# Gate/up weights of experts 8 to 27 in one 8 MB transfer each, with the residual reordered at a stride of eight

## The chip, the cores and the metric

The kernel runs on one core of a Trainium2 chip. The metric is device time in microseconds (us) of one execution; the time given for a kernel is the median of several. Beside it stands one profiled execution, whose trace gives all durations here. Engines: TensorE (PE in the rows; PEld are its weight loads), VectorE (DVE), ScalarE (ACT), GpSimd (POOL), SyncE (SP). SP issues nearly all transfers; they run on 16 DMA engines, which write 128 partitions of on-chip memory.

## The reference

One decoder block over 256 tokens of width 1024, all in float32: a norm, attention of two kinds, a projection added to the input (the sum is called x1), then a mixture of 32 experts, of which each token uses its top four, and a last norm. What the change touches is the mixture:

```python
gu = xb @ w_gate_up[e] + b_gate_up[e]          # 1024 -> 2048, 8 MB of weights an expert
gate = jnp.minimum(gu[:, :D_FF], SWIGLU_LIMIT)
up = jnp.clip(gu[:, D_FF:], -SWIGLU_LIMIT, SWIGLU_LIMIT)
act = (up + 1.0) * (gate * jax.nn.sigmoid(SWIGLU_ALPHA * gate))
y = (act @ w_down[e] + b_down[e]) * g[:, None]  # 1024 -> 1024, 4 MB of weights an expert
```

The weights of all 32 experts, 403 MB, are read once from HBM whatever the router chooses.

## The kernel before

After the attention (up to about 146 us) the experts run in order, two to a pair: the even expert is half 0, the odd one half 1. For each expert TensorE multiplies the gathered tokens by the gate/up weights (`times_gate_up`, L973, 64 matmuls of 512 columns), then adds the last expert's result into the sums of the tokens (`combine`, L949), turns the activation (L646), and multiplies by the down weights (L1022 in the loop, L1044 outside it, 32 matmuls). In an odd expert the gather of the next pair's tokens (L930, 32 matmuls against x1) stands between the two. DVE and ACT make the activation, the selection and the copies out of PSUM.

The weights go through rings. `gu_ring` has 16 rows, eight for each half (the eight blocks of 128 contraction rows of one expert, 1 MB each); the down weights have one buffer of 4 MB for each half. SP issues transfers strictly in order: gate/up of an expert, down of it, then the next expert. Before each it waits until TensorE has used the rows that are overwritten (`gu_used` counts pairs of rows, `dn_used` halves of a down block).

There are two forms of load. The small form, used for experts 0 to 5 and 28 to 31, brings gate/up in four transfers of 2 MB (the first and the last experts partly in 1 MB or less) and down in two, each of 16 KB per partition; TensorE waits for each (`gu_in`). The wide form, used in SP's loop from pair `FIRST` = 3 on (experts 6 to 27), brings gate/up in two transfers of 4 MB (`load_wide`, L285: four rows, 32 KB per partition, contiguous in HBM) and down in one of 4 MB. TensorE then waits on `gu_wide` at the first and the fifth of an expert's eight rows, and SP issues each half again once its four rows are used.

For a partition to get contiguous bytes, the contraction index must be dealt to partitions in groups: partition p takes rows p*j to p*j+j-1 of a block of 128*j. With j = 2 (experts 0 to 3) x1 is read with a stride in the gather; from expert 4 on j = 4, and x1 itself is reordered once, in four steps of 512 columns, by ACT (copy to a PSUM bank, L622) and DVE (copy back with the stride, L1510), while TensorE is at the gate/up of expert 2. TensorE waits for it (`x1_turned`) before it goes on to that expert's next stage. The weight of the norm is loaded in the same order (`ffn_4`).

Of the kernel before, what the change touches and what calls it, by code (L numbers as in the profile page):

```python
# [25 lines left out]
ACT = mybir.ActivationFunctionType  # L26
# [20 lines left out]
FIRST = 3  # L47
# [4 lines left out]
def moe_block(nc, x, attn_norm_w, w_in, lq1, lk1, lq2, lk2, subln_w, w_out, ffn_norm_w, router_w, router_b,  # L52
              w_gate_up, b_gate_up, w_down, b_down, final_norm_w, out):
    ctx = ExitStack()
    with ctx:
# [3 lines left out]
        def sem(name):  # L59
            return ctx.enter_context(nc.semaphore(name))  # L60
# [18 lines left out]
        ffn_4 = prm[:, 0:KT]  # L79
# [10 lines left out]
        def part(a, n):  # L90
            return shared[:, a:a + n]
# [36 lines left out]
        sig_t = actT = part(2048, 512)  # L128
        combT = part(3328, 256)
# [20 lines left out]
        gu_wide = [sem(f"gu_wide{i}") for i in range(4)]  # L150
# [100 lines left out]
        def _(sp):  # L251
# [22 lines left out]
            gu_v4 = w_gate_up[0, :, :, :].rearrange("e (q p j) c -> p e q (j c)", p=P, j=4)  # L274
# [3 lines left out]
            def load_gu(e, half, q):  # L278
                s = 4 * half + q
                w = gu_v[:, e, q, :] if e < 4 else gu_v4[:, e, q // 2, 2 * WS * (q % 2):2 * WS * (q % 2 + 1)]  # L280
                sp.dma_start(gu_ring[:, 2 * s:2 * s + 2, :].rearrange("p j c -> p (j c)"), w).then_inc(gu_in[s], 16)

            def load_wide(e, half, q):
                r = GUN * half + 4 * q
                sp.dma_start(gu_ring[:, r:r + 4, :].rearrange("p (e j) c -> p e (j c)", e=1),  # L285
                             gu_v4[:, bass.ds(e, 1), q, :]).then_inc(gu_wide[2 * half + q], 16)
# [57 lines left out]
            gu(5)  # L344
            dn(5)

            def load_gu_half(j, e, half):
                for q in range(2):
                    sp.wait_ge(gu_used, j * GUN + (4 * half + 2 * q + 2 - GUN + EXTRA))
                    load_wide(e + half, half, q)  # L350
# [30 lines left out]
            last4 = gu_v4[:, NE - 1, 1, :].rearrange("p (j c) -> p j c", j=4)  # L381
# [81 lines left out]
        def _(act):  # L463
# [124 lines left out]
            def expert(j, half, last=False):  # L588
# [12 lines left out]
                else:  # L601
# [6 lines left out]
            act.dma_start(ffn_4.rearrange("p (q j) -> p q j", j=4),  # L608
                          ffn_norm_w.rearrange("o (q p j) -> p (o q) j", p=P, j=4)).then_inc(ffn_in, 16)
# [9 lines left out]
            for i in range(2 * TT):  # L619
                if i:  # L620
                    act.wait_ge(x1_turned, i)
                nc.scalar.activation(bank[7][:, :], xres[:, i // 2, 512 * (i % 2):512 * (i % 2 + 1)], ACT.Copy)\  # L622
                    .then_inc(x1_copied, 1)
# [18 lines left out]
        def _(pe):  # L642
# [349 lines left out]
            def gate_up(j, half, tail=False, ks=range(KT), b0=2, wide=True, late=0):  # L992
                for k in ks:
                    s = 4 * half + k // 2
                    if tail and 4 <= k < 7:
                        pe.wait_ge(gu_tail[k - 4], 16)
                    elif tail and k % 2 == 0:
                        pe.wait_ge(gu_in[s], 16 * (FIRST + 2))
                    elif late and k % 2 == 0:
                        pe.wait_ge(gu_in[s], 16 * (FIRST + late) + parts_more(s))  # L1000
                    elif late:
                        pass
                    elif wide and k % 4 == 0:
                        pe.wait_ge(gu_wide[2 * half + k // 4], j * 16 - 16 * (FIRST - 1))
                    elif not wide and k % 2 == 0:
                        pe.wait_ge(gu_in[s], j * 16 + 16 + parts_more(s))
# [102 lines left out]
            pe.wait_ge(x1_turned, 2 * TT)  # L1109
# [31 lines left out]
        def _(dve):  # L1141
# [281 lines left out]
            def keep_xg(v, w=ffn_4):  # L1423
# [84 lines left out]
            for i in range(2 * TT):  # L1508
                dve.wait_ge(x1_copied, i + 1)
                V.tensor_copy(xres[:, i // 2, 512 * (i % 2):512 * (i % 2 + 1)].rearrange("t (j p) -> t j p", j=4),  # L1510
                              bank[7][:, :].rearrange("t (p j) -> t j p", j=4)).then_inc(x1_turned, 1)
# [43 lines left out]
```

## Time and profile before

| | |
|---|---|
| median of 3 runs | 1050.72 us (1050.12 to 1052.27) |
| the profiled execution | 1050.19 us, of which the span from the first to the last instruction is 1048.5 us |
| mean granted clock of TensorE | 0.991 of full |
| busy share of the span | PE 96%, PEld 41%, DVE 22%, ACT 11%, POOL 2% |
| transfers | 423.85 MB in 28026 packets, mean 404 GB/s over the span |

Busy shares are means over the whole span; they don't say what a stage waits for. A granted clock of 1.00 is TensorE's full 2.4 GHz, 0.50 is 1.2 GHz. The duration of a merged row of the timeline runs from its first instruction's start to its last one's end, so that it can overlap the next row a little; distances between starts are free of that.

### The profile page before, as it was taken

The numbers are of one execution on the slowest core, as the hardware profiler recorded it, in microseconds if no ns is written. First come the engines' busy times: TensorE is split into PE (matmuls) and PEld (weight loads), VectorE is DVE, ScalarE is ACT, GpSimd is POOL, SyncE is SP. The second block draws the span as 40 slices with busy tenths as digits, with TensorE's granted clock in tenths as the row PEclk, the third lists the DMA queues.
The fourth block names the chain that finished last, engine by engine and source line by source line (L and its number), as shares of the span: only waits on it lengthen the run. The fifth ranks groups of instructions, "written<-read, shape, count | busy, mean of one in ns | idle before, by whom it ended". The sixth has DMA issues, their size and how long they took to land.

```text
span 1048.5 us, 11964 instructions
## 1 busy us (share of the span) xinstructions
PE 1011.5 (96%) x4953; PEld 431.2 (41%) x4953; DVE 231.4 (22%) x515; ACT 118.1 (11%) x275; POOL 21.7 (2%) x39
## 2 busy tenths in 40 slices
PE   9999999999999999999999989898998989899996
PEld 8686543434343434343434333242433333243422
DVE  4666542221111111111111111021211111021111
ACT  1143411110000000000000000000000000000001
POOL 1001400000000000000000000000000000000000
PEclk9999999999999999999999999999999999999999
DMA  9991489999999999999999999999999999999996
GB/s 324 419 387 49 197 343 421 424 428 427 435 429 431 433 429 431 431 434 433 431 430 431 434 430 431 434 430 433 431 433 434 430 430 433 428 427 426 428 423 256
DMA packets 28026, 423.85 MB, mean 404 GB/s; under 512 B 5392, under 2 KB 5408, under 8 KB 11008
## 3 DMA queue, kind: packets, MB, share of 16 engines
q1 hardware_dynamic: 25680, 422.80, 95.1%
q10 hardware_dynamic: 2320, 0.67, 0.3%
q8 instruction: 20, 0.33, 0.1%
q14 instruction: 6, 0.05, 0.0%
HBM read 422.41 MB, written 1.05 MB: 404 GB/s over the span
## 4 chain that ended last, share of the span: by engine, by line
PE 64%; DMA 28%; DVE 4%; SPq 2%; ACT 1%; issue 1%; another core or an unknown queue 0%; DVEq 0%; POOL 0%
PE psum L973 31%; DMA gu_ring<-in_w_gate_up_dram 27%; PE psum L1022 8%; PE psum L1044 5%; PE psum L930 3%; PE psum L646 3%; PE psum L804 3%; PE psum L693 3%; PE psum L669 3%; PE psum L689 1%; PE psum L675 1%; DVE mixed L1461 1%; SPq L384 1%; DVE mixed L1457 1%; DVE mixed L1459 1%
## 5 line engine op out<-in xcount | busy, mean ns | idle before, releaser
L973 PE MATMUL psum<-gu_ring,mixed 128*64 128x512 f32 x2048 | 456.9, 603 | 21.0 <-DMA gu_ring<-in_w_gate_up_dram 20.6
L973 PEld LDWEIGHTS psum<-gu_ring,mixed 128*64 128x64 f32 x2048 | 145.8, 139 | 310.8 <-issue 273.0
L1457 DVE TENSOR_SCALAR mixed<-psum 128x512 f32<-128x512 f32 x32 | 22.1, 692 | 412.2 <-PE psum L973 412.2
L1022 PE MATMUL psum<-dn_ring,mixed 128*64 128x512 f32 x352 | 78.0, 595 | 2.2 <-ACT mixed L578 2.2
L1022 PE MATMUL psum<-mixed 128*64 128x512 f32 x352 | 78.0, 595 | 0.0
L1414 DVE TENSOR_TENSOR mixed<-posm,iota 128x256 f32<-128x256 f32 x47 | 20.0, 425 | 243.4 <-PE psum L646 243.0
L596 ACT ACTIVATE mixed<-psum 128x512 f32<-128x512 f32 x30 | 17.9, 597 | 434.5 <-PE psum L973 434.5
L949 PE MATMUL psum<-mixed 64*128 64x512 f32 x256 | 63.6, 615 | 0.7 <-ACT mixed L582 0.7
L930 PE MATMUL psum<-mixed,xres 128*128 128x128 f32 x480 | 56.2, 275 | 0.0
L930 PEld LDWEIGHTS psum<-mixed,xres 128*128 128x128 f32 x480 | 55.2, 193 | 0.0
L646 PE MATMUL psum<-ident,mixed 128*128 128x128 f32 (+1 forms) x251 | 48.1, 300 | 3.4 <-DVE mixed L1343 0.5
L582 ACT ACTIVATE mixed<-psum 128x512 f32<-128x512 f32 x32 | 19.1, 597 | 272.4 <-PE psum L1022 190.0
L646 PEld LDWEIGHTS psum<-ident,mixed 128*128 128x128 f32 (+1 forms) x251 | 31.6, 178 | 43.3 <-issue 28.9
L1022 PEld LDWEIGHTS psum<-dn_ring,mixed 128*64 128x64 f32 x352 | 25.1, 137 | 50.8 <-issue 50.8
L1022 PEld LDWEIGHTS psum<-mixed 128*64 128x64 f32 x352 | 24.3, 137 | 45.3 <-issue 44.0
L949 PEld LDWEIGHTS psum<-mixed 64*128 64x128 f32 x256 | 22.0, 186 | 41.8 <-issue 40.2
L1044 PE MATMUL psum<-mixed 128*64 128x512 f32 x160 | 35.4, 595 | 0.5 <-ACT mixed L578 0.5
L1044 PE MATMUL psum<-dn_ring,mixed 128*64 128x512 f32 x160 | 35.4, 595 | 0.5
L1427 DVE TENSOR_TENSOR mixed<-psum,prm 128x512 f32<-128x512 f32 x28 | 19.4, 692 | 52.1 <-PE psum L930 52.1
L804 PE MATMUL psum<-dn_ring,mixed 128*128 128x512 f32 x64 | 29.9, 601 | 0.0
L693 PE MATMUL psum<-gu_ring 128*128 128x256 f32 x128 | 29.1, 382 | 0.0
L578 ACT ACTIVATE mixed<-psum 128x512 f32<-128x512 f32 x32 | 19.1, 597 | 87.2 <-PE psum L646 87.2
(166 smaller groups left out, 534.9 us busy)
## 6 DMA issues: line engine op xcount, KB each, us to landing
gu_ring<-in_w_gate_up_dram SPq DMA_DIRECT2D x44, 4096.0 KB, 46.4
gu_ring<-in_w_gate_up_dram SPq DMA_DIRECT2D x35, 2048.0 KB, 18.3
dn_ring<-in_w_down_dram SPq DMA_DIRECT2D x11, 4096.0 KB, 44.6
mixed<-in_w_down_dram SPq DMA_DIRECT2D x11, 4096.0 KB, 45.4
dn_ring<-in_w_down_dram SPq DMA_DIRECT2D x9, 2048.0 KB, 17.1
mixed<-in_w_down_dram SPq DMA_DIRECT2D x8, 2048.0 KB, 15.5
gu_ring<-in_w_in_dram SPq DMA_DIRECT2D x11, 1024.0 KB, 17.3
gu_ring<-in_w_gate_up_dram SPq DMA_DIRECT2D x9, 1024.0 KB, 7.9
```

The lines of the kernel that those rows point to most:

```text
L646: return nc.tensor.transpose(dst, src, ident[0:rows, 0:rows])
L669: last = mm(bank[b][:, c:c + T], w[:, P * m:P * (m + 1)], hT[:, k, :], start=(k == 0 and m % 2 == 0), stop=(k == KT - 1), skip_group_check ...
L693: last = mm(bank[h][:, T * m:T * (m + 1)], w[:, c:c + P], hT[:, k, :], start=(k == 0 and m == 0), stop=(k == KT - 1), skip_group_check=True)
L804: last = mm(bank[2 * a + c][:, :], mixT[:, kt, P * a:P * (a + 1)], dn_ring[:, kt // 2, w0:w0 + 512], start=(kt == 0), stop=(kt == KT - 1))
L930: last = mm(bank[b][:, c:c + P], rows, sel[:, a, :, :].rearrange("p e n -> p (e n)"), start=(a == 0), stop=(a == TT - 1))
L949: last = mm(bank[(0, 5)[a] + c][:, :], combT[rows, P * a:P * (a + 1)], yrow[rows, :], start=False, stop=True, skip_group_check=True)
L973: last = mm(bank[b0 + b][CAP * c:CAP * (c + 1), :], xg[:, k, CAP * half:CAP * (half + 1)], group(w, c), start=False, stop=(k == KT - 1), s ...
L1022: last = mm(bank[4][CAP * c:CAP * (c + 1), :], actT[:, a0:a0 + CAP], dn_whole[half][:, k // 2, w0:w0 + 512], start=False, stop=(k == KT - ...
L1044: last = mm(bank[4][CAP * c:CAP * (c + 1), :], actT[:, a0:a0 + CAP], dn_slot[slot][:, k // 2 % 2, w0:w0 + 512], start=False, stop=(k == KT ...
L1414: return V.tensor_tensor(dst, posm[:, :, bass.ds(c, n)].unsqueeze(3).broadcast_to(four), iota[:, :].unsqueeze(1).unsqueeze(1).broadcast_to ...
L1427: V.tensor_tensor(xg[:, 4 * b:4 * b + 4, :], bank[2 + b][:, :].rearrange("p (k n) -> p k n", k=4), w[:, 4 * b:4 * b + 4].unsqueeze(2).broa ...
L1457: chain(V.tensor_scalar(up_t, bank[b0 + 1][:, :], 1.0 - LIMIT, 1.0 + LIMIT, ALU.max, ALU.min))
```

## The change

Experts 8 to 27 get their gate/up weights in one transfer of 8 MB, 64 KB per partition and contiguous in HBM (j = 8). The loop starts a pair later (`FIRST` = 4): experts 6 and 7 are loaded in the small form, in j = 8 order. TensorE waits once per gate/up, and SP issues the next load of a half once its eight rows are used. x1 is reordered with a stride of eight over all 1024 columns, in two steps through a buffer in on-chip memory (`x1_stage`, which lies over the activation's buffers) in place of four through PSUM. The small loads of experts 4 to 7 and 28 to 31 take 16 KB per partition out of rows of 64 KB.

```diff
@@ -44,7 +44,7 @@
 FAR = 1e30
 WS = 2048
 GUN, DNN = 8, 2
-FIRST = 3
+FIRST = 4
 SCRATCH = 256
 EXTRA = 3
 
@@ -76,7 +76,7 @@
         prm = sb("prm", [P, 17])
         rb = sb("rb", [P, NE])
         ffn_p = sb("ffn_p", [P, KT])
-        ffn_4 = prm[:, 0:KT]
+        ffn_8 = prm[:, 0:KT]
         st = sb("st", [P, 64])
         more_rounds = sb("more_rounds", [P, 1], I32)
 
@@ -126,6 +126,7 @@
         xg = part(3584, 1024).rearrange("p (k n) -> p k n", k=KT)
         up_t = act_t = part(2560, 512)
         sig_t = actT = part(2048, 512)
+        x1_stage = part(2048, D)
         combT = part(3328, 256)
         yrow = part(4608, 512)
         sel = part(5248, 256).rearrange("p (a e n) -> p a e n", a=TT, e=2)
@@ -147,7 +148,7 @@
         w_in_in = [sem(f"w_in_in{i}") for i in range(12)]
         w_out_in = [sem(f"w_out_in{i}") for i in range(4)]
         gu_in = [sem(f"gu_in{i}") for i in range(GUN)]
-        gu_wide = [sem(f"gu_wide{i}") for i in range(4)]
+        gu_wide = [sem(f"gu_wide{i}") for i in range(2)]
         dn_wide = [sem(f"dn_wide{i}") for i in range(2)]
         x1_copied = sem("x1_copied")
         x1_turned = sem("x1_turned")
@@ -271,19 +272,18 @@
                                  w_in_v[:, 2 * q:2 * q + 2, D * g:D * (g + 1)]).then_inc(w_in_in[s], 16)
             w_out_v = w_out.rearrange("o (k p) c -> p (o k) c", p=P)
             gu_v = w_gate_up[0, :, :, :].rearrange("e (q p j) c -> p e q (j c)", p=P, j=2)
-            gu_v4 = w_gate_up[0, :, :, :].rearrange("e (q p j) c -> p e q (j c)", p=P, j=4)
+            gu_v8 = w_gate_up[0, :, :, :].rearrange("e (p j) c -> p e (j c)", p=P)
             dn_v = w_down[0, :, :, :].rearrange("e (p q k) c -> p e q (k c)", p=P, k=4)
             dn_v8 = w_down[0, :, :, :].rearrange("e (p k) c -> p e (k c)", p=P)
 
             def load_gu(e, half, q):
                 s = 4 * half + q
-                w = gu_v[:, e, q, :] if e < 4 else gu_v4[:, e, q // 2, 2 * WS * (q % 2):2 * WS * (q % 2 + 1)]
+                w = gu_v[:, e, q, :] if e < 4 else gu_v8[:, e, 2 * WS * q:2 * WS * (q + 1)]
                 sp.dma_start(gu_ring[:, 2 * s:2 * s + 2, :].rearrange("p j c -> p (j c)"), w).then_inc(gu_in[s], 16)
 
-            def load_wide(e, half, q):
-                r = GUN * half + 4 * q
-                sp.dma_start(gu_ring[:, r:r + 4, :].rearrange("p (e j) c -> p e (j c)", e=1),
-                             gu_v4[:, bass.ds(e, 1), q, :]).then_inc(gu_wide[2 * half + q], 16)
+            def load_wide(e, half):
+                sp.dma_start(gu_ring[:, GUN * half:GUN * (half + 1), :].rearrange("p (e j) c -> p e (j c)", e=1),
+                             gu_v8[:, bass.ds(e, 1), :]).then_inc(gu_wide[half], 16)
 
             def load_dn(e, half, q):
                 slot = 2 * half + q
@@ -341,13 +341,13 @@
             dn(3)
             gu(4)
             dn(4)
-            gu(5)
-            dn(5)
+            for e in range(5, 2 * FIRST):
+                gu(e)
+                dn(e)
 
             def load_gu_half(j, e, half):
-                for q in range(2):
-                    sp.wait_ge(gu_used, j * GUN + (4 * half + 2 * q + 2 - GUN + EXTRA))
-                    load_wide(e + half, half, q)
+                sp.wait_ge(gu_used, j * GUN + (4 * half + 4 - GUN + EXTRA))
+                load_wide(e + half, half)
 
             def load_dn_both(j, e, half):
                 for q in range(DNN):
@@ -378,7 +378,7 @@
             load_gu_late(j, NE - 2, 0)
             load_dn_both(j, NE - 2, 0)
             load_gu_late(j, NE - 2, 1, range(2))
-            last4 = gu_v4[:, NE - 1, 1, :].rearrange("p (j c) -> p j c", j=4)
+            last4 = gu_v8[:, NE - 1, 4 * WS:8 * WS].rearrange("p (j c) -> p j c", j=4)
             sp.wait_ge(gu_used, j * GUN - 1 + EXTRA)
             sp.dma_start(gu_ring[:, 12, :], last4[:, 0, :]).then_inc(gu_tail[0], 16)
             sp.dma_start(gu_ring[:, 13, :], last4[:, 1, :]).then_inc(gu_tail[1], 16)
@@ -605,8 +605,8 @@
             act.wait_ge(gu_used, 4 + EXTRA)
             nc.scalar.activation(sig_t, bank[2][:, :], ACT.Sigmoid, scale=ALPHA).then_inc(sig_ready, 1)
             keep_actT(1)
-            act.dma_start(ffn_4.rearrange("p (q j) -> p q j", j=4),
-                          ffn_norm_w.rearrange("o (q p j) -> p (o q) j", p=P, j=4)).then_inc(ffn_in, 16)
+            act.dma_start(ffn_8.rearrange("p (o j) -> p o j", o=1),
+                          ffn_norm_w.rearrange("o (p j) -> p o j", p=P)).then_inc(ffn_in, 16)
             act.wait_ge(gu_used, 8 + EXTRA)
             nc.scalar.activation(yrow, bank[5][:, :], ACT.Sigmoid, scale=ALPHA).then_inc(sig_ready, 1)
             act.wait_ge(act_ready, 2)
@@ -616,11 +616,12 @@
             keep_y(2 * DNN)
             keep_comb(2)
             act.wait_ge(combT_ready, 2)
-            for i in range(2 * TT):
-                if i:
-                    act.wait_ge(x1_turned, i)
-                nc.scalar.activation(bank[7][:, :], xres[:, i // 2, 512 * (i % 2):512 * (i % 2 + 1)], ACT.Copy)\
-                    .then_inc(x1_copied, 1)
+            act.wait_ge(dn_used, 2 * DNN)
+            for a in range(TT):
+                if a:
+                    act.wait_ge(x1_turned, a)
+                nc.scalar.activation(x1_stage, xres[:, a, :], ACT.Copy).then_inc(x1_copied, 1)
+            act.wait_ge(x1_turned, TT)
             with act.Fori(0, more * PAIRS + (PAIRS - 2)) as i:
                 expert(i + 1, 0)
                 expert(i + 1, 1)
@@ -1000,8 +1001,8 @@
                         pe.wait_ge(gu_in[s], 16 * (FIRST + late) + parts_more(s))
                     elif late:
                         pass
-                    elif wide and k % 4 == 0:
-                        pe.wait_ge(gu_wide[2 * half + k // 4], j * 16 - 16 * (FIRST - 1))
+                    elif wide and k == 0:
+                        pe.wait_ge(gu_wide[half], j * 16 - 16 * (FIRST - 1))
                     elif not wide and k % 2 == 0:
                         pe.wait_ge(gu_in[s], j * 16 + 16 + parts_more(s))
                     for b in range(2):
@@ -1106,7 +1107,7 @@
             begin_sum(1, 0)
             expert(0, 1, nth_down(1, 1), turned=False)
             gate_up(1, 0, wide=False)
-            pe.wait_ge(x1_turned, 2 * TT)
+            pe.wait_ge(x1_turned, TT)
             for j in range(1, FIRST):
                 expert(j, 0, nth_down(j + 1, 0))
                 gate_up(j, 1, wide=False)
@@ -1420,7 +1421,7 @@
                 V.tensor_tensor(selg, selg, gates[:, :, bass.ds(gate_c, 1)].unsqueeze(3).broadcast_to(four),
                                 ALU.mult).then_inc(selg_ready, 1)
 
-            def keep_xg(v, w=ffn_4):
+            def keep_xg(v, w=ffn_8):
 
                 for b in range(2):
                     dve.wait_ge(gather_done, v * 2 + (b + 1))
@@ -1505,10 +1506,11 @@
             keep_xg(2, ffn_p)
             dve.wait_ge(selT_done, 2)
             choose(4, 2, link)
-            for i in range(2 * TT):
-                dve.wait_ge(x1_copied, i + 1)
-                V.tensor_copy(xres[:, i // 2, 512 * (i % 2):512 * (i % 2 + 1)].rearrange("t (j p) -> t j p", j=4),
-                              bank[7][:, :].rearrange("t (p j) -> t j p", j=4)).then_inc(x1_turned, 1)
+            for a in range(TT):
+                dve.wait_ge(x1_copied, a + 1)
+                V.tensor_copy(xres[:, a, :].rearrange("t (j p) -> t j p", j=KT),
+                              x1_stage.rearrange("t (p j) -> t j p", j=KT)).then_inc(x1_turned, 1)
+            dve.wait_ge(x1_turned, TT)
             dve.wait_ge(ffn_in, 16 * 2)
             with dve.Fori(0, more * PAIRS + (PAIRS - 2)) as i:
                 pair(i + 1)
```

## Rows read from the trace of the kernel before

**Rows 1.** The page: busy time, and GB/s of the span's 40 slices.
```profile
PE 1011.5 (96%) x4953; PEld 431.2 (41%) x4953; DVE 231.4 (22%) x515; ACT 118.1 (11%) x275; POOL 21.7 (2%) x39
...
GB/s 324 419 387 49 197 343 421 424 428 427 435 429 431 433 429 431 431 434 433 431 430 431 434 430 431 434 430 433 431 433 434 430 430 433 428 427 426 428 423 256
```

**Rows 2.** Busy time in stretches: us, engines, PEclk, DMA share, GB/s.
```profile
190.00:280.00 90.00, 89.20 (x448) 35.60 (x446) 17.44 (x33) 10.07 (x19) 0.00 (x0) 1.00 1.01 429
300.00:600.00 300.00, 297.73 (x1486) 116.07 (x1486) 50.04 (x93) 23.92 (x46) 0.00 (x0) 1.00 1.00 432
...
930.00:1020.00 90.00, 87.30 (x424) 31.46 (x422) 12.44 (x24) 7.07 (x14) 0.00 (x0) 1.00 1.01 426
```

**Rows 3.** Timeline of TensorE, undisturbed pair: start, us, work.
```profile
232.50 13.95 PE L973 MATMUL psum<-gu_ring,mixed 128*64 128x512 f32 x64
...
260.88 13.90 PE L973 MATMUL psum<-gu_ring,mixed 128*64 128x512 f32 x64
...
286.00 4.51 PE L973 MATMUL psum<-gu_ring,mixed 128*64 128x512 f32 x20
```

**Rows 4.** Timeline of TensorE, the last experts (idle before, releaser in brackets).
```profile
850.94 8.78 PE L973 MATMUL psum<-gu_ring,mixed 128*64 128x512 f32 x32 [2.63 <-DMA gu_ring<-in_w_gate_up_dram]
...
909.24 8.78 PE L973 MATMUL psum<-gu_ring,mixed 128*64 128x512 f32 x32 [2.63 <-DMA gu_ring<-in_w_gate_up_dram]
917.95 1.99 PE L949 MATMUL psum<-mixed 64*128 64x512 f32 x8
...
932.44 13.90 PE L973 MATMUL psum<-gu_ring,mixed 128*64 128x512 f32 x64
...
957.55 14.04 PE L973 MATMUL psum<-gu_ring,mixed 128*64 128x512 f32 x64
...
986.01 10.47 PE L973 MATMUL psum<-gu_ring,mixed 128*64 128x512 f32 x48
997.31 3.65 PE L973 MATMUL psum<-gu_ring,mixed 128*64 128x512 f32 x16 [0.83 <-DMA gu_ring<-in_w_gate_up_dram]
...
1012.09 3.65 PE L973 MATMUL psum<-gu_ring,mixed 128*64 128x512 f32 x16
1017.15 7.09 PE L973 MATMUL psum<-gu_ring,mixed 128*64 128x512 f32 x32 [1.41 <-DMA gu_ring<-in_w_gate_up_dram]
1024.61 3.65 PE L973 MATMUL psum<-gu_ring,mixed 128*64 128x512 f32 x16 [0.37 <-DMA gu_ring<-in_w_gate_up_dram]
1028.20 1.99 PE L949 MATMUL psum<-mixed 64*128 64x512 f32 x8
```

**Rows 5.** Waits of TensorE after 600 us: total, times, longest.
```profile
PE psum L973 <- DMA gu_ring<-in_w_gate_up_dram: 20.6, 12, 2.6
```

**Rows 6.** Microsecond stretches after a wait: columns as in rows 2.
```profile
910.00:911.00 1.00, 1.00 (x6) 0.38 (x4) 0.00 (x0) 0.00 (x0) 0.00 (x0) 0.50 0.84 360
...
913.00:914.00 1.00, 1.00 (x8) 0.30 (x6) 0.00 (x0) 0.00 (x0) 0.00 (x0) 1.00 0.99 426
```

**Rows 7.** Line 285 from 560 to 920 us: issue to landing.
```profile
DMA to landing us min/median/max: 46.9/49.9/51.0
```

**Rows 8.** Timeline of SP's issues: start, us, line.
```profile
321.66 7.13 SPq L285 DMA_DIRECT2D gu_ring<-in_w_gate_up_dram  x2
...
969.82 0.37 SPq L383 DMA_DIRECT2D gu_ring<-in_w_gate_up_dram  x1
```

**Rows 9.** Line 331, loads of 1 MB: issue to landing.
```profile
DMA to landing us min/median/max: 5.0/7.3/8.6
```

**Rows 10.** Timeline around x1's turn: ACT, DVE, TensorE.
```profile
207.32 0.60 ACT L622 ACTIVATE psum<-xres 128x512 f32<-128x512 f32 x1
...
212.03 0.69 DVE L1510 COPY xres<-psum 128x512 f32<-128x512 f32 x1 [0.67 <-ACT psum L622]
...
220.98 1.99 PE L949 MATMUL psum<-mixed 64*128 64x512 f32 x8
```

**Rows 11.** Line 469, ACT over 1024 columns: ns min, median, max.
```profile
L469 ACT ACTIVATE mixed<-xres x4: 1049/1053/1060, 7.0 to 144.9; 128x1024 f32<-128x1024 f32 x4
```


## The prediction

> **What bounds the kernel now.** I read the page first, then the kernel in stretches, then the PE timeline of the last experts. TensorE is busy for 96% of the span, but its busy share is no bound by itself: the slices show the transfers running at 421 to 435 GB/s from the seventh slice to the last but one [rows 1]. The stretches show DMA share 1.00 throughout [rows 2]. So two chains run side by side, and they are nearly equal.
>
> TensorE's chain: from the start of one gate/up to the start of the next it needs 260.88 - 232.50 = 28.38 us after an odd expert (with the gather) and 286.00 - 260.88 = 25.12 us after an even one, 53.50 us a pair [rows 3]. DMA's chain: two matmul starts that wait for the same half of a weight block lie 909.24 - 850.94 = 58.30 us apart [rows 4], 29.15 us an expert. DMA is 4.8 us a pair slower. TensorE lives on a stock of loaded blocks at first, eats it, and from about 600 us on waits: 12 waits, 20.6 us in all, 2.6 at the most [rows 5].
>
> The reader should see how narrow the end is. The gate/up of expert 27 waits for its second half until 909.24; after it TensorE runs without a wait through 28 and 29, and the three waits left are 0.83, 1.41 and 0.37 us [rows 4]. The end is set by the transfers, and TensorE has 2.6 us of slack against them.
>
> **The change part by part.**
>
> *Packets.* A wide expert is 16 gate/up and 8 down packets of 32 KB for each of the 16 DMA engines: 29.15 / 24 = 1.2146 us each. From 909.24 (expert 27's gate/up landed) to 997.31 (expert 30's) pass 8 packets of 32 KB and 128 of 16 KB [rows 4]: (88.07 - 9.72) / 128 = 0.6121 us. So a packet costs 0.6025 us per 16 KB and a fixed 0.0097 us. The trace has no 64 KB packet; going on along this line saves 8 x 0.0097 = 0.077 us an expert, 1.55 us over experts 8 to 27. Experts 6 and 7 go back to 16 KB packets: 24 more each, 0.46 us lost. Net 1.1 us gained. Bounds: the rates of the stretches (426 GB/s with 16 KB, 432 with 32 KB [rows 2]) give a fixed 0.017 us and a net gain of 1.9 us; if 64 KB is cut back to 32 KB pieces, nothing is gained and 0.46 us lost. I take 1.1, as single waits time it better than rounded rates.
>
> *A larger transfer has no visible setup to save.* Two 2 MB transfers take 16 x 0.6121 = 9.79 us, one of 4 MB takes 8 x 1.2146 = 9.72 us: 0.08 us less for one transfer fewer, already in the sum above. The Trainium skill, page "SBUF — State Buffer", section "The DMA setup-cost knee", puts a fixed cost of about 2 us on every transfer and advises the largest single one; its estimate for 20 transfers fewer would be 40 us. The trace does not agree, by that 0.08 us.
>
> *One wait instead of two.* Before, k = 0 to 3 ran while the second half was landing. Now TensorE can't begin an expert's gate/up until all 8 MB are there. While DMA is the slower chain this costs nothing: each gate/up starts at the landing, and 53.50 us fit in 58.15 (58.30 less 2 x 0.077). It costs at the handover to the last four experts, whose weights come in small pieces as before. In the old run, expert 27 had half its matmuls done at the landing; now it has all 13.9 us ahead. From that landing, without a wait: 28.38 to the gate/up of 28 [rows 3], 957.55 - 932.44 = 25.11 to that of 29, 986.01 - 957.55 = 28.46 to that of 30, 1012.09 - 986.01 - 0.83 = 25.25 to that of 31 [rows 4], and 13.90 for its matmuls [rows 3]: 121.10 us. The old run needed 1028.20 - 909.24 = 118.96. TensorE has become the end, 2.14 us later. Everything behind it (activation, last down, combine, norm) is unchanged.
>
> *The clock.* After the 2.63 us wait that ends at 909.24 the granted clock was 0.50 (1.2 GHz) and by 913 us 1.00 again [rows 6], and the 32 matmuls took 917.95 - 909.24 = 8.71 us in place of 6.95: 1.76 us. In the old run that fell into slack. In the new steady state the odd expert waits 29.07 - 25.12 = 3.95 us, or 2.88 if the pair before was slowed: both longer than the wait that dropped the clock at expert 27. With the drop the path from landing to the end is 3.90 us longer, without it 2.14. The Trainium skill, page "TensorE: Matmul & The Clock Gate", section "HAM oscillation — how this bites in real kernels", says that waits for DMA between bursts of matmuls throttle the clock, so that the next burst begins slow; by that rule the sum is the one with the drop, and the rows at 910 us agree.
>
> *Release of buffers.* A half of the ring is refilled once all eight of its rows are used, not after four. Is DMA ever without work? Deep in the loop a load is issued at least 46.9 us before it lands [rows 7], of which 9.7 are its own. The first half now leaves with the second (a wait of 2.63 and 6.95 of matmuls later), and both 6.95 later than the second did, since 13.9 us of matmuls in place of 6.95 follow the landing: 46.9 - 9.7 - 9.6 - 7.0 leaves about 20. The narrow place is the first wide load. In the old run the second half of expert 8 was issued by 328.8 [rows 8]; counting back 19 experts of 29.15 us from 909.24, it landed at 355.4, so the transfer ahead of the whole block landed at 336.0. That is 7.2 us of cover for an issue that needs some 2.6 us (a 1 MB load of 2.4 us landed at the least 5.0 us after issue [rows 9]). Nothing is lost; the cover gone, each us late would be one on the end. A pair earlier, with the loop still starting at expert 6, the cover would be 4.8 us less and the load late by some 0.2. The pair that moves out of the loops brings the same matmuls, and six issues an expert in place of three on a queue that stands waiting for freed rows between them: price 0. At the end the last pieces of expert 31 are issued at 969.82 [rows 8] and waited for at 1017.15 [rows 4]: about 6 us later still leaves 40.
>
> *x1.* The old chain of four ACT and four DVE copies (0.69 each) ends at 212.72, under a gate/up that ends at 220.98 [rows 10]; only then does TensorE ask for it. Two ACT copies of 1024 columns at 1.05 [rows 11] and two DVE copies at 2 x 0.69 = 1.38 take 4.9 us: even begun where the old chain ended they are done by 217.6, and at twice the DVE price by 220.3. The wait for the down that frees the staging columns is one that ACT's copy of y makes anyway. Price 0; without that cover, up to 5 us.
>
> *Steps of the small loads.* Loads of experts 4, 5 and 28 to 31 step over 64 KB in place of 32 KB. The early stretch, part of it without any step, ran at 429 GB/s, the end with steps at 426 [rows 2]: if the step made that difference and doubled it, 4 x 19.6 x 0.7% = 0.5 us. I take 0.
>
> Sum on the profiled execution's 1050.19 us (span 1048.5 plus 1.7 around it): + 3.90 - 1.08 = + 2.8, **1053.0 us**. This execution lies 0.5 below the median of 1050.72.
>
> **The rivals.**
>
> *No slow clock at expert 27.* The sum is + 2.14 - 1.08 = + 1.1: 1051.2 us. For it: after a pair that was slowed the wait is 2.88 us, little more than the 2.63 seen to drop the clock; against it, no wait gets shorter than that.
>
> *Packets stay 32 KB.* The diff sets shapes, not packets. Then + 3.90 + 0.46: 1054.6 (1052.8 without the drop).
>
> *The wide load is slower.* If 64 KB runs made gate/up as slow as the 16 KB stretch (426 in place of 432 GB/s), 20 x 19.4 us x 1.4% = 5.4 us come on top: near 1060. Nothing in the rows speaks for it: rate rose from 16 to 32 KB.
>
> *Faster: a transfer has a fixed price that the change saves.* To fall under the old time by 2.1 us the DMA chain must gain 4.3 us by expert 27 without the drop, 6.0 with it, that is 0.24 to 0.32 us a removed transfer; full 2 us (the figure of the knee) would give some 40 off, near 1014. The measured 0.08 us speaks against it.
>
> **How the numbers follow.** Forecast (drop, small packet gain) 0.48; no drop 0.20; packets stay 0.14; slower wide load 0.07; faster by a transfer price 0.05; something else, near no change, 0.06. A measurement of this kernel can tell about 0.2%, 2.1 us, from no change. The forecast's + 2.8 lies just beyond that: of its 0.48 I count 0.38 as slower, 0.10 as same. Packets stay: 0.12 and 0.02; slower load all slower. Slower 0.57; same 0.10 + 0.18 + 0.02 + 0.06 = 0.36; faster 0.05 and 0.02 of the no-drop case, 0.07. The range: below, no drop with the large packet gain (1050.4) less the 0.6 us by which runs fall under their median; above, 32 KB packets (1054.6) plus the 1.5 us by which they exceed it: 1049.8 to 1056.1, 0.82 of the cases. The forecast's own range is 1052.2 to 1053.5.
>
> **What would show it.** Packets of 64 KB and fewer of them; pairs 58.15 us apart in the loop; one wait per gate/up, the odd one of 3 to 4 us, with a granted clock of 0.5 behind it; TensorE running from expert 27's landing to the last gate/up without a wait for DMA, 123 us; the last gate/up ending about 2.8 us later. Wrong would be: a wait for DMA in the last gate/up (DMA still the end), a gap in the transfers near 335 us, or pairs more than 0.3 us from 58.15.

## The result, and the profile after

The changed kernel takes 1053.9 us (median of 12 runs, 1053.08 to 1056.73); the old one, run again beside it, 1051.3 us (median of 12). The ratio is 1.0025, with a 95% interval from 1.0018 to 1.0033: slower by about 2.6 us, with the whole interval above no change. The profiled execution is one of 1054.58 us, with a span of 1051.9.

The page of the changed kernel: busy time, GB/s of the 40 slices, and packets.

```profile
PE 1012.7 (96%) x4953; PEld 433.1 (41%) x4953; DVE 230.8 (22%) x513; ACT 117.8 (11%) x273; POOL 21.7 (2%) x39
...
GB/s 322 421 384 38 208 334 415 428 427 428 427 428 447 432 427 428 429 431 441 437 431 429 434 436 434 431 424 435 431 439 437 436 436 429 417 427 428 427 419 208
DMA packets 25884, 423.88 MB, mean 403 GB/s; under 512 B 5040, under 2 KB 5056, under 8 KB 10656
```

The same line of the old kernel's page:

```profile
DMA packets 28026, 423.85 MB, mean 404 GB/s; under 512 B 5392, under 2 KB 5408, under 8 KB 11008
```

The engines' shares are those of [rows 1], and the rates outside the loop are close to them. The packets show whether the 64 KB pieces stayed whole. Of 8 KB and more there are 25884 - 10656 = 15228, where the old execution had 28026 - 11008 = 17018: 1790 fewer. Twenty experts with 128 packets of 64 KB in place of 256 of 32 KB are 2560 fewer, and experts 6 and 7 in pieces of 16 KB are 768 more, together 1792 fewer: the 64 KB packets came out as such.

The timeline of TensorE in the last experts answers to [rows 4]. Line numbers are one higher than in the old kernel (L974 is the gate/up, L950 the combine behind it).

```profile
851.14 15.65 PE L974 MATMUL psum<-gu_ring,mixed 128*64 128x512 f32 x64 [2.88 <-DMA gu_ring<-in_w_gate_up_dram]
...
909.27 15.65 PE L974 MATMUL psum<-gu_ring,mixed 128*64 128x512 f32 x64 [2.87 <-DMA gu_ring<-in_w_gate_up_dram]
...
939.34 13.90 PE L974 MATMUL psum<-gu_ring,mixed 128*64 128x512 f32 x64
...
964.37 13.95 PE L974 MATMUL psum<-gu_ring,mixed 128*64 128x512 f32 x64
...
992.75 13.90 PE L974 MATMUL psum<-gu_ring,mixed 128*64 128x512 f32 x64
...
1017.78 13.96 PE L974 MATMUL psum<-gu_ring,mixed 128*64 128x512 f32 x64
1031.67 1.99 PE L950 MATMUL psum<-mixed 64*128 64x512 f32 x8
```

The two starts that waited lie 909.27 - 851.14 = 58.13 us apart, where the old kernel had 58.30. From 909.27 on not one gate/up waits for DMA: 28 begins at 939.34, 29 at 964.37, 30 at 992.75, 31 at 1017.78, and the last ends at 1031.67. From landing to end pass 122.40 us, against 118.96 before. TensorE is the end now.

The microseconds behind that wait (start and end, length, busy us of five engines with counts, granted clock, DMA share, GB/s) answer to [rows 6]; below them TensorE's waits after 500 us, which answer to [rows 5]:

```profile
908.00:909.00 1.00, 0.00 (x0) 0.00 (x0) 0.00 (x0) 0.00 (x0) 0.00 (x0) 1.00 1.07 459
...
911.00:912.00 1.00, 1.00 (x6) 0.38 (x4) 0.00 (x0) 0.00 (x0) 0.00 (x0) 0.50 1.07 459
...
914.00:915.00 1.00, 1.00 (x8) 0.41 (x6) 0.00 (x0) 0.00 (x0) 0.00 (x0) 1.00 1.03 442
```

```profile
PE psum L974 <- DMA gu_ring<-in_w_gate_up_dram: 24.2, 10, 3.8
```

The clock fell to 0.50 (1.2 GHz) after a wait of 2.87 us, and the 64 matmuls took 15.6 us in place of 13.9. There are ten waits in place of twelve, and they are longer, 2.4 us in the mean in place of 1.7 and 3.8 at the most; none of them is in the last four experts.

The timeline around x1's turn, which answers to [rows 10], and the time from issue to landing of a wide load, which answers to [rows 7]:

```profile
210.51 1.06 ACT L623 ACTIVATE mixed<-xres 128x1024 f32<-128x1024 f32 x1 [1.17 <-DVE xres L1511]
...
211.60 1.10 DVE L1511 COPY xres<-mixed 128x1024 f32<-128x1024 f32 x1 [1.12 <-ACT mixed L623]
...
221.94 1.99 PE L950 MATMUL psum<-mixed 64*128 64x512 f32 x8
```

```profile
DMA to landing us min/median/max: 27.3/42.2/44.0
```

The turn ends at 212.70, nine microseconds before TensorE needs it. The shortest of the 20 wide loads is the first, at 27.3 us from issue to landing, of which an estimated 19.4 (16 packets of 1.2146) are its own. So even there the queue had 7.9 us of other work ahead of it, and never ran empty.

One difference has nothing to do with the change. The chain of this execution begins with a load that lands later:

```profile
1.73 6.11 DMA gu_ring<-in_w_in_dram
```

In the old execution the same piece took 5.16 us. Over the eight traces whose chain begins with it (those of three experiments, one pair more, more experts in halves and expert 26 in halves too, begin otherwise) it took 5.16 to 6.30 us. If everything up to 909 us is later here by the same 0.95 us, the landing at 909.27, which stands 0.03 after the old 909.24, is a gain of 0.92 us. This correction is good to some 0.3 us: in the two kernels below whose transfers are the old ones, expert 27 landed at 910.30 and 910.36, 1.06 and 1.12 us after the old 909.24, with first loads 1.14 and 0.78 us longer.

### The profile page after: what moved, and what is told of

Its sections match the earlier page's. It is cut to its first block, busy times and chain, and to the rows that moved or that the text cites. A ratio compares the mean times of both kernels' runs of the same rounds, so it can differ in the third digit from the quotient of the medians.

```text
span 1051.9 us, 11860 instructions
## 1 busy us (share of the span) xinstructions
PE 1012.7 (96%) x4953; PEld 433.1 (41%) x4953; DVE 230.8 (22%) x513; ACT 117.8 (11%) x273; POOL 21.7 (2%) x39
## 2 busy tenths in 40 slices
DMA packets 25884, 423.88 MB, mean 403 GB/s; under 512 B 5040, under 2 KB 5056, under 8 KB 10656
## 4 chain that ended last, share of the span: by engine, by line
PE 62%; DMA 33%; DVE 3%; ACT 1%; issue 0%; SPq 0%; DVEq 0%; POOL 0%
PE psum L974 33%; DMA gu_ring<-in_w_gate_up_dram 32%; PE psum L1045 8%; PE psum L805 3%; PE psum L694 3%; PE psum L1023 3%; PE psum L670 3%; PE psum L647 3%; PE psum L931 2%; PE psum L690 1%; PE psum L676 1%; DVE mixed L1462 1%; DVE mixed L1458 1%; DVE mixed L1460 1%; DMA gu_ring<-in_w_in_dram 1%; ACT mixed L578 0%
## 5 line engine op out<-in xcount | busy, mean ns | idle before, releaser
L974 PE MATMUL psum<-gu_ring,mixed 128*64 128x512 f32 x2048 | 457.2, 605 | 24.2 <-DMA gu_ring<-in_w_gate_up_dram 24.2
L974 PEld LDWEIGHTS psum<-gu_ring,mixed 128*64 128x64 f32 x2048 | 147.4, 139 | 313.1 <-issue 282.9
L596 ACT ACTIVATE mixed<-psum 128x512 f32<-128x512 f32 x30 | 17.9, 597 | 439.8 <-PE psum L974 439.8
L950 PE MATMUL psum<-mixed 64*128 64x512 f32 x256 | 63.6, 615 | 0.7 <-ACT mixed L582 0.7
L582 ACT ACTIVATE mixed<-psum 128x512 f32<-128x512 f32 x32 | 19.1, 597 | 272.3 <-PE psum L1023 172.7
L1045 PE MATMUL psum<-dn_ring,mixed 128*64 128x512 f32 x192 | 42.5, 595 | 0.6
L1045 PE MATMUL psum<-mixed 128*64 128x512 f32 x192 | 42.5, 595 | 0.5 <-ACT mixed L578 0.5
L1023 PEld LDWEIGHTS psum<-dn_ring,mixed 128*64 128x64 f32 x320 | 22.8, 137 | 46.2 <-issue 46.2
L950 PEld LDWEIGHTS psum<-mixed 64*128 64x128 f32 x256 | 22.0, 186 | 41.8 <-issue 40.2
L1023 PEld LDWEIGHTS psum<-mixed 128*64 128x64 f32 x320 | 22.1, 137 | 41.2 <-issue 40.0
L1428 DVE TENSOR_TENSOR mixed<-psum,prm 128x512 f32<-128x512 f32 x28 | 19.4, 692 | 52.1 <-PE psum L931 52.1
L670 PE MATMUL psum<-gu_ring 128*128 128x256 f32 x128 | 28.2, 380 | 1.2 <-DMA gu_ring<-in_w_in_dram 1.2
L694 PE MATMUL psum<-gu_ring 128*128 128x256 f32 x128 | 29.1, 382 | 0.0
## 6 DMA issues: line engine op xcount, KB each, us to landing
mixed<-in_w_down_dram SPq DMA_DIRECT2D x10, 2048.0 KB, 19.4
```

Of the source, the lines that this page charges most:

```text
L670: last = mm(bank[b][:, c:c + T], w[:, P * m:P * (m + 1)], hT[:, k, :], start=(k == 0 and m % 2 == 0), stop=(k == KT - 1), skip_group_check ...
L694: last = mm(bank[h][:, T * m:T * (m + 1)], w[:, c:c + P], hT[:, k, :], start=(k == 0 and m == 0), stop=(k == KT - 1), skip_group_check=True)
L950: last = mm(bank[(0, 5)[a] + c][:, :], combT[rows, P * a:P * (a + 1)], yrow[rows, :], start=False, stop=True, skip_group_check=True)
L974: last = mm(bank[b0 + b][CAP * c:CAP * (c + 1), :], xg[:, k, CAP * half:CAP * (half + 1)], group(w, c), start=False, stop=(k == KT - 1), s ...
L1023: last = mm(bank[4][CAP * c:CAP * (c + 1), :], actT[:, a0:a0 + CAP], dn_whole[half][:, k // 2, w0:w0 + 512], start=False, stop=(k == KT - ...
L1045: last = mm(bank[4][CAP * c:CAP * (c + 1), :], actT[:, a0:a0 + CAP], dn_slot[slot][:, k // 2 % 2, w0:w0 + 512], start=False, stop=(k == KT ...
```

## The experiments

The theory: the transfers gain about 1 us by larger packets; the loss is made at one place, where TensorE gets the last whole expert and stands with 13.9 us of matmuls at its landing in place of 7, with a slow clock on top, and the four experts that are left don't suffice to make that up. The rivals put the loss into the loop (a cost per expert, slower transfers), into the small loads of experts 6 and 7, or into the way x1 is reordered. All ratios are against the old kernel on the same chip, whose median was 1051.3 to 1051.4 us.

### Expert 27 in two halves

```diff
+            for q in range(2):
+                sp.wait_ge(gu_used, j * GUN + (4 + 2 * q + 2 - GUN + EXTRA))
+                sp.dma_start(gu_ring[:, GUN + 4 * q:GUN + 4 * q + 4, :].rearrange("p j c -> p (j c)"),
+                             gu_v8[:, NE - 5, 4 * WS * q:4 * WS * (q + 1)]).then_inc(gu_split[q], 16)
...
+                    elif split:
+                        if k % 4 == 0:
+                            pe.wait_ge(gu_split[k // 4], 16)
```

> The changed kernel, but the gate/up weights of expert 27 alone, the last wide one, come in two transfers of 4 MB with a wait each. Theory (the loss is made at the handover, where TensorE gets expert 27 whole and has 13.9 us of matmuls ahead in place of 7): the time falls from 1.0025 of the old kernel to about 0.999, since the gain in packets of about 1 us stays and the end is the transfers' again; waits for DMA of 0.4 to 1.4 us reappear in the last two gate/ups. Rival (the loss is in the loop itself, by slower transfers or one wait per expert in each of 20 experts): one expert of 20 gives back a twentieth, and the time stays at 1.002 to 1.0025.

Measured: 1050.4 us, ratio 0.9992 (0.9983 to 1.0). One expert of twenty gives back the whole loss, 3.5 us against the changed kernel. Its timeline of TensorE:

```profile
906.06 13.96 PE L983 MATMUL psum<-gu_ring,mixed 128*64 128x512 f32 x64
...
1016.75 7.09 PE L983 MATMUL psum<-gu_ring,mixed 128*64 128x512 f32 x32 [0.22 <-DMA gu_ring<-in_w_gate_up_dram]
1024.21 3.65 PE L983 MATMUL psum<-gu_ring,mixed 128*64 128x512 f32 x16 [0.37 <-DMA gu_ring<-in_w_gate_up_dram]
1027.80 1.99 PE L959 MATMUL psum<-mixed 64*128 64x512 f32 x8
```

Expert 27's gate/up now starts at 906.06, ahead of its last landing (its second half was issued at 866.6 and landed 42.5 us later, near 909.1), and the waits for DMA are back in the last gate/up (0.22 and 0.37 us): the end is the transfers' again. It ends 0.40 us earlier than in the old kernel, though this execution's first load took 0.52 longer; the packets' gain is there, 0.9 us with the correction above. The rival of a cost per expert is gone.

### The wait alone, in every wide expert

```diff
-                    elif wide and k % 4 == 0:
-                        pe.wait_ge(gu_wide[2 * half + k // 4], j * 16 - 16 * (FIRST - 1))
+                    elif wide and k == 0:
+                        for q in range(2):
+                            pe.wait_ge(gu_wide[2 * half + q], j * 16 - 16 * (FIRST - 1))
```

> The old kernel with its transfers of 4 MB untouched; only TensorE waits for both halves ahead of the first row of each wide gate/up. Theory: the wait alone makes the loss, without the packets' gain of 0.9 to 1.1 us and with the slow clock at expert 27: + 3.9 us less the 0.4 that a slightly different wait can make, ratio 1.003 to 1.004. Pairs in the loop stay 58.3 us apart. Rival (the loss comes of the transfers' form, of the small loads of experts 6 and 7, or of the reordering of x1): no change, 1.000.

Measured: 1054.72 us, ratio 1.003 (1.0021 to 1.0039).

```profile
852.00 13.95 PE L973 MATMUL psum<-gu_ring,mixed 128*64 128x512 f32 x64 [2.01 <-DMA gu_ring<-in_w_gate_up_dram]
...
910.30 16.35 PE L973 MATMUL psum<-gu_ring,mixed 128*64 128x512 f32 x64 [3.86 <-DMA gu_ring<-in_w_gate_up_dram]
...
1033.46 1.99 PE L949 MATMUL psum<-mixed 64*128 64x512 f32 x8
```

The pairs stay 910.30 - 852.00 = 58.30 us apart. From landing to the end of the last gate/up: 1033.46 - 910.30 = 123.16 us. The old transfers, the old order of rows and the old treatment of x1 are all in this kernel, and the loss is there without any of the change's other parts. That leaves no need for the small loads of experts 6 and 7 or for x1 as a cause.

### The wait alone, at expert 27 alone

```diff
+                    elif whole:
+                        if k == 0:
+                            for q in range(2):
+                                pe.wait_ge(gu_wide[2 * half + q], j * 16 - 16 * (FIRST - 1))
...
-            gate_up(j, 1)
+            gate_up(j, 1, whole=True)
```

> The old kernel, all transfers untouched; TensorE waits for both halves at one place only, ahead of the gate/up of expert 27. Theory (the loss is made at the handover): nearly all of what the wait in every expert cost, ratio 1.002 to 1.004 (2.1 us without the slow clock, 3.9 with it; the wait there is near 10 us, so the clock falls for sure, perhaps twice as long, up to 5.6 us). Rival (each expert's wait in the loop costs a little): a twenty-second part of it, ratio 1.000.

Measured: 1055.22 us, ratio 1.0034 (1.0021 to 1.0048): one wait makes as much of a loss as all 22.

```profile
910.36 15.91 PE L973 MATMUL psum<-gu_ring,mixed 128*64 128x512 f32 x64 [9.92 <-DMA gu_ring<-in_w_gate_up_dram]
...
1033.09 1.99 PE L949 MATMUL psum<-mixed 64*128 64x512 f32 x8
```

After a wait of 9.92 us the matmuls took 15.85 us, and from landing to end pass 122.73. The slow clock cost 1.95 here, not the 3.5 that I had allowed for a wait of that length: part of the slow time fell into the wait itself. In this trace the granted clock was at 0.50 from 906 us on, four microseconds ahead of the landing, and back at 1.00 by 915.

### One transfer of 8 MB with packets of 32 KB

```diff
-            def load_wide(e, half, q):
...
+            def load_wide(e, half):
+                sp.dma_start(gu_ring[:, GUN * half:GUN * (half + 1), :].rearrange("p (e q j) c -> p e q (j c)", e=1, q=2),
+                             gu_v4[:, bass.ds(e, 1), :, :]).then_inc(gu_wide[half], 16)
```

> The changed kernel's transfers and waits (one of 8 MB an expert, FIRST = 4), but in the old order of contraction rows, so that the packets are of 32 KB and x1 is reordered as in the old kernel. Theory (a packet has a fixed cost of 0.0097 us, a transfer none): the loop's pairs are 58.3 us apart as in the old kernel, and the time is 1.5 us above the changed kernel's, ratio about 1.004. Rival (what the change gains in the loop comes of fewer transfers): pairs 58.13 us apart and the time of the changed kernel, 1.0025.

Measured: 1055.51 us (5 runs), ratio 1.0037 (1.0024 to 1.005).

```profile
851.97 16.96 PE L972 MATMUL psum<-gu_ring,mixed 128*64 128x512 f32 x64 [3.21 <-DMA gu_ring<-in_w_gate_up_dram]
...
910.26 13.95 PE L972 MATMUL psum<-gu_ring,mixed 128*64 128x512 f32 x64 [1.64 <-DMA gu_ring<-in_w_gate_up_dram]
...
1031.03 1.99 PE L948 MATMUL psum<-mixed 64*128 64x512 f32 x8
```

The pairs are 910.26 - 851.97 = 58.29 us apart, as with two transfers of 4 MB (58.30) and not as with 64 KB packets (58.13). The packets are of 32 KB: its page counts 17788 of 8 KB and more, 2560 above the changed kernel's 15228. So the gain of the loop is one of packets, or of the longer runs in HBM that go with them, which no run separates; halving the number of transfers is worth 0.01 us a pair here. The Trainium skill, page "SBUF — State Buffer", section "The DMA setup-cost knee", gives every transfer a fixed cost of about 2 us; under a queue that is never empty none of it is seen. This profiled execution was the fastest of its five, 1053.15 us: the clock did not fall at expert 27, and landing to end took 120.77 us. The rows show what was different there: expert 25 came out of a longer slow stretch (16.96 us from 851.97, where the changed kernel had 15.65), so the wait ahead of expert 27 was 1.64 us in place of 2.87. The changed kernel's own runs spread over 3.6 us, but the clock can't be shown to be the reason: the old kernel's twelve spread over 3.4, with the slow clock in its slack.

### The clock held up

```diff
             expert(j, 0, None)
+            for _ in range(FILL):
+                gate_up_bias(j * 2 + 2, 1)
             gate_up(j, 1)
...
```

> The changed kernel with TensorE kept at work during part of its longest waits: ahead of the odd expert's gate/up in the loop it computes that gate/up's bias matmuls four more times (16 matmuls, about 2.5 us, overwritten by themselves). Theory (the clock's fall after the wait at expert 27 costs 1.7 us of the loss): the granted clock stays at 1.00 in the loop, the way from expert 27's landing to the end of the last gate/up falls from 122.4 to about 120.8 us, and the ratio to about 1.001. Rival (the slow clock is absorbed as in the old kernel, and the loss is the wait alone): ratio stays at 1.0025.

The same lines stand in the loop and again ahead of expert 27. Measured: 1052.28 us, ratio 1.0011 (1.0003 to 1.002). The timeline, and a microsecond that begins 1.7 us after the wait at expert 27 (columns as above):

```profile
851.19 15.65 PE L975 MATMUL psum<-gu_ring,mixed 128*64 128x512 f32 x64 [1.92 <-DMA gu_ring<-in_w_gate_up_dram]
...
909.31 13.95 PE L975 MATMUL psum<-gu_ring,mixed 128*64 128x512 f32 x64 [0.94 <-DMA gu_ring<-in_w_gate_up_dram]
...
1030.01 1.99 PE L951 MATMUL psum<-mixed 64*128 64x512 f32 x8
```

```profile
911.00:912.00 1.00, 1.00 (x8) 0.35 (x6) 0.00 (x0) 0.00 (x0) 0.00 (x0) 1.00 1.07 459
```

In the loop the clock still fell after every other odd wait (851.19: 15.6 us for 64 matmuls), so that part of the expectation failed. At expert 27, which follows a slowed pair and waited 0.94 us in place of 1.92, it stayed at 1.00, so this trace owes the full clock there in part to which pairs were slowed, and the way from landing to end is 1030.01 - 909.31 = 120.70 us, 1.70 less than in the changed kernel. That is the price of the slow clock: the medians differ by 1.6 us, and what remains of the loss at a full clock is the late start. The Trainium skill, page "TensorE: Matmul & The Clock Gate", section "HAM oscillation — how this bites in real kernels", describes such a slow start after waits for DMA; the traces agree, with 1.70 us for one.

### One pair more in the wide loop

```diff
-            with sp.Fori(0, more * PAIRS + (PAIRS - FIRST - 2)) as i:
+            with sp.Fori(0, more * PAIRS + (PAIRS - FIRST - 1)) as i:
...
-            j = more * PAIRS + (PAIRS - 2)
-            for half in range(2):
-                load_gu_late(j, NE - 4, half)
-                load_dn_both(j, NE - 4, half)
```

> The changed kernel with one pair more in the wide loop: experts 28 and 29 too come whole. Theory (TensorE makes up some 4.6 us a pair on the transfers after the last whole expert, and here has one pair less to do it in): from expert 29's landing to the end of the last gate/up 28.4 + 25.2 + 13.9 = 67.5 us, where the changed kernel needed 64.2 from the same landing, and 1.76 more if the clock falls at 29; packets give 0.6 back: 2.7 to 4.5 us above the changed kernel, ratio 1.005 to 1.007. Rival (the cost is a fixed one of the change of form, wherever it lies): as the changed kernel less 0.6 us, 1.002.

Measured: 1057.56 us (5 runs), ratio 1.0057 (1.0043 to 1.0071), 3.4 us above the changed kernel by the ratios (3.7 by the medians). The trace is of the fastest of the five, 1056.05 us.

```profile
966.77 13.95 PE L970 MATMUL psum<-gu_ring,mixed 128*64 128x512 f32 x64 [1.55 <-DMA gu_ring<-in_w_gate_up_dram]
...
1034.06 1.99 PE L946 MATMUL psum<-mixed 64*128 64x512 f32 x8
```

From expert 29's landing to the end: 1034.06 - 966.77 = 67.29 us, the sum of 67.5 that was expected without a slow clock. The loss is no fixed price of a change of form; it depends on how many experts are left to make it up.

### The loop from expert 6 on

```diff
-FIRST = 4
+FIRST = 3
```

> The changed kernel with FIRST = 3: experts 6 and 7 too come in one transfer of 8 MB. Theory: 0.6 us less for their packets, and the first wide load is issued about 0.2 us too late for the transfers to go on without a gap, so 1.002 to 1.0025 and at most a hole of under 1 us in the transfers near 277 us. Rival (the small loads of experts 6 and 7 are what the change loses by): back to 1.000. Third: the first load is late by several us and the time rises by as much.

Measured: 1053.88 us, ratio 1.0024 (1.0015 to 1.0033): no change against the changed kernel.

```profile
908.32 15.65 PE L974 MATMUL psum<-gu_ring,mixed 128*64 128x512 f32 x64 [2.88 <-DMA gu_ring<-in_w_gate_up_dram]
...
1030.72 1.99 PE L950 MATMUL psum<-mixed 64*128 64x512 f32 x8
```

The small loads of experts 6 and 7 are not the loss. Of the 0.4 us that I expected net, 0.1 came, which is less than the correction for the first load is good to: expert 27 landed at 908.32, in an execution whose first load took 5.25 us, so 908.2 against the changed kernel's 908.3 when both are put to the old kernel's 5.16. A hole in the transfers that might account for the rest I could not read from the trace, where a packet of 2.4 us is as long as the hole.

### More experts in halves

```diff
+            for half in range(2):
+                load_gu_split(SMALL, 2 * SMALL + half, half)
+                load_dn_wide(SMALL, 2 * SMALL, half)
...
-                load_gu_late(j, NE - 4, half)
+            load_gu_split(j, NE - 4, 0)
```

> The kernel with expert 27 in two halves, and experts 6, 7 and 28 also in two transfers of 4 MB with packets of 32 KB (and the down weights of 6 and 7 in one) in place of the small form. Theory (the end is the transfers', 0.0097 us a packet): 0.5 us less for experts 6 and 7 and 0.15 for 28, the time 1.5 us under the old kernel's, ratio 0.9985. Rival (TensorE's slack behind the transfers is used up): no gain over the kernel with expert 27 in halves, 0.9992 or more.

Measured: 1049.97 us, ratio 0.9989 (0.998 to 0.9998): the lowest median of the study, though its interval and that of the kernel with expert 27 in halves (0.9983 to 1.0) overlap.

```profile
851.14 16.83 PE L991 MATMUL psum<-gu_ring,mixed 128*64 128x512 f32 x64 [3.84 <-DMA gu_ring<-in_w_gate_up_dram]
...
907.50 13.95 PE L991 MATMUL psum<-gu_ring,mixed 128*64 128x512 f32 x64
...
1014.32 13.95 PE L991 MATMUL psum<-gu_ring,mixed 128*64 128x512 f32 x64
1028.20 1.99 PE L967 MATMUL psum<-mixed 64*128 64x512 f32 x8
```

Here the rival has its part, in the one execution traced: no wait for DMA is left in the last gate/up. Expert 25 came out of a longer slow stretch (16.8 us of matmuls from 851.14), expert 27 began at 907.50 without a wait, and TensorE ran through to 1028.20. In this execution the packets' gain is more than this TensorE chain can use.

### Expert 26 in halves too

```diff
-            load_gu_half(j, NE - 6, 0)
+            load_gu_split(j, NE - 6, 0)
```

> The kernel with experts 6, 7, 27 and 28 in two transfers of 4 MB, and expert 26 too, so that TensorE stands at the handover as it does in the old kernel, 2.6 us ahead of the transfers. Theory (in the kernel before this one TensorE had become the end again, since it came out of a slow stretch at expert 25 with no wait left in the last gate/up): waits for DMA come back in the last two gate/ups, 0.08 us is lost in packets of expert 26, and the time is 1.5 us under the old kernel's, ratio 0.9985. Rival (the packets' saving is all given back by something in the transfers): 0.9992 as with expert 27 alone in halves, with waits for DMA in the last gate/up.

Measured: 1050.89 us, ratio 0.9995 (0.9986 to 1.0004). The expected 0.9985 lies just outside the interval, and what the rival said, no gain over 0.9992 with waits in the last gate/up, is what came.

```profile
1014.10 3.65 PE L991 MATMUL psum<-gu_ring,mixed 128*64 128x512 f32 x16 [1.03 <-DMA gu_ring<-in_w_gate_up_dram]
1019.01 7.09 PE L991 MATMUL psum<-gu_ring,mixed 128*64 128x512 f32 x32 [1.25 <-DMA gu_ring<-in_w_gate_up_dram]
1026.47 3.65 PE L991 MATMUL psum<-gu_ring,mixed 128*64 128x512 f32 x16 [0.38 <-DMA gu_ring<-in_w_gate_up_dram]
1030.06 1.99 PE L967 MATMUL psum<-mixed 64*128 64x512 f32 x8
```

The waits for DMA came back, as expected, but the last piece of expert 31 was waited for until 1026.47, 2.3 us later than with expert 27 alone in halves (1024.21), with the same rates over the last stretch (425 and 426 GB/s from 930 to 1020 us). The trace is of the slowest of the eleven runs (1052.05 us, 1.2 above their median), and its first projection began 0.54 us later than in the kernel it is set against (8.08 and 7.54 us), so most of those 2.3 us may belong to this execution and not to the kernel. That the median is 1.0 us above the forecast one stays open.

## Why the prediction was right

*Bound.* That DMA and TensorE are two chains of nearly equal length, with 2.6 us of slack at the end, was the step that decided. The two runs with the wait alone show it: without any change to a transfer, a wait at one expert moves the end by 3.9 us at the median.

*Packets.* Forecast 58.15 us a pair, measured 58.13. The net gain at expert 27's landing was forecast as 1.08 us; it measured 0.92, after the late first load is taken out, a correction good to some 0.3.

*Handover.* Forecast 121.10 us from landing to end at a full clock: 120.70 and 120.77 in the two traces in which expert 27 came whole and the clock stayed up. The steps that the forecast took from rows of the old kernel held a little idle time: 25.11 and 25.25 us, where the changed kernel took 25.03 twice. With the slow clock forecast 122.86, measured 122.40. The odd wait of 2.88 us behind a slowed pair measured 2.87, the one of 3.95 measured 3.8.

*Slow clock.* Priced at 1.76, measured at 1.70. The forecast gave it about 7 chances in 10 against the case without it. The changed kernel's one trace has it; that the other case can occur is shown by the trace with packets of 32 KB alone. How often the changed kernel's runs have it is not shown.

*Price 0.* x1's turn was over 9 us before it was needed; its DVE copy took 1.10 us, not the 1.38 that I worked out from the PSUM copies. No hole opened at the first wide load, whose cover was forecast as 7.2 us and measured 7.9.

*The sum.* + 2.8 was forecast, + 2.6 measured between medians. In the traces the last gate/up ends 1031.67 - 1028.20 = 3.47 us later, of which 0.95 is the first load: + 2.52, made of 3.44 more from landing to end (3.90 forecast) and 0.92 less at the landing (1.08 forecast). The two terms missed by 0.46 and 0.16, and part of that cancelled. The absolute 1053.0 stood on a profiled execution that proved 1.1 us under the old kernel's median over more runs; with that median it would have been 1054.1, for 1053.9 measured, so that most of the 0.9 us between 1053.0 and 1053.9 comes of the execution chosen. Packets in 32 KB pieces, a slower wide load and a price of transfers did not occur. The figure of near 1014 us given for that last rival was out of reach by the old trace: TensorE's waits for these weights sum to 20.6 us there, and the slow matmuls behind five of them to some 8.5 (8.78 us in place of 7.09 each), so that by this estimate faster transfers alone could not have brought the kernel under about 1021.

## What to carry to other kernels

Merging the transfers of a stream that is never empty saves only the fixed part of its packets (here about 0.01 us each), while the consumer loses its early start; that is free as long as the transfers are slower, and has to be paid at the last merged block, so leave that block in pieces. Before such a change, sum the consumer's work from the last whole landing to the end and set it against the way it takes now: 121 us against 119, less the 1 us of the packets, told the sign here. A saving in the bound that is larger than the next chain's slack (2.6 us here) can't come out whole: in the trace of the kernel with more experts in halves no wait for DMA was left in the last gate/up.

## What the runs showed of the hardware

A DVE copy of 128x1024 float32 within on-chip memory, written in order and read at a stride of eight elements, took 1.10 us, less than two PSUM copies of 512 columns (0.69 each). A packet of 64 KB went through whole, and one transfer of 8 MB moved no faster than two of 4 MB in packets of the same size. The first weights landed 5.16 to 6.30 us after issue in the eight traces that begin with them; where the transfers were otherwise the old ones, expert 27's weights landed about 1.1 us later with the late loads of 5.94 and 6.30.
